# Sparse attention: the penalty of unselected blocks carried by the rows of the keys' low part

## What was changed

The low halves of the selected keys' `kL` are no longer a copy of the low part: its rows 64 to 79 now hold the block pattern. A new tile `qP` holds, for four heads at a time, the queries' high part in rows 0 to 63 and the penalty of the 16 blocks in rows 64 to 79, the same for each head. The second product of a selected piece runs over these 80 rows and adds the penalty too; the third product is gone. The product of the queries' low part with the keys' low part is no longer part of the selected scores. ScalarE fills `qP` with two copies (four heads each) and writes the penalty to it in one copy of 16 x 512; VectorE writes the low part of the selected keys once instead of twice.

```diff
 # keys, stage before
+                        if br == 0:
+                            dve.tensor_tensor(kL[0][0:64, cols], bank[6 + n % 2][0:64, 0:m * P], kH[0][0:64, cols].bitcast(F32),
+                                              ALU.subtract).then_inc(kl, 2)
+                            return
                         for p0 in (0, 64):
-                            dve.tensor_tensor(kL[br][p0:p0 + 64, cols], bank[6 + n % 2][0:64, 0:m * P], kH[br][0:64, cols].bitcast(F32),
+                            dve.tensor_tensor(kL[1][p0:p0 + 64, cols], bank[6 + n % 2][0:64, 0:m * P], kH[1][0:64, cols].bitcast(F32),
                                               ALU.subtract).then_inc(kl, 1)
 # tiles
-            expandb = at("expandb", X + 77, [NSEL, S], BF16)
+            qP = at("qP", X + 77, [64 + NSEL, NH // 2, P], F32R)
-            penT = at("penT", X + 74.6875, [NSEL, P], BF16)
+            SECOND_HALF = units.index(("slc", NH // 2 - 1)) + 1
 # TensorE, scores
                         pe.matmul(dst, qS[:, h, :], kH[br][:, cols], start=True, stop=False)
-                        masked = kind == "slc" or a == 0
-                        last = pe.matmul(dst, qS[:, h, :], kL[br][:, cols], start=False, stop=not masked)
                         if kind == "slc":
-                            last = pe.matmul(dst, penT[:, :], expandb[:, cols], start=False, stop=True)
-                        elif a == 0:
+                            if n == first_piece[u]:
+                                pe.wait_ge(qp_ok, 1 + h // (NH // 2))
+                            last = pe.matmul(dst, qP[:, h % (NH // 2), :], kL[0][0:64 + NSEL, cols], start=False, stop=True)
+                        else:
+                            last = pe.matmul(dst, qS[:, h, :], kL[1][:, cols], start=False, stop=a != 0)
+                        if kind == "win" and a == 0:
                             last = pe.matmul(dst, identb[:, :], windowb[:, :], start=False, stop=True)
 # ScalarE
                     if u == "pen":
-                        act.copy(penT[:, :], b[0:NSEL, 0:P]).then_inc(t_out, 1)
+                        act.copy(qP[64:64 + NSEL, :, :], with_dim(b[0:NSEL, 0:P], 1, NH // 2)).then_inc(t_out, 1)
...
+                def high_halves(n):
+                    act.copy(qP[0:64, :, :], qS[0:64, n * (NH // 2):(n + 1) * (NH // 2), :].bitcast(F32)).then_inc(qp_ok, 1)
+
+                high_halves(0)
                 act.wait_ge(ex_in, 16)
-                act.copy(expandb[:, :], expandf[:, :]).then_inc(ex_ok, 1)
+                act.copy(kL[0][64:64 + NSEL, :], expandf[:, :]).then_inc(ex_ok, 1)
...
+                    if s == SECOND_HALF:
+                        act.wait_ge(scores_full, first_piece[SECOND_HALF])
+                        high_halves(1)
```

More of the change, by code:

```diff
@@ L1306, in sparse_attention @@
             LAST_TABLE_USE = {h: units.index(("slc", h)) for h in range(NH)}
-            ex_ok = sem("d_expand")
+            ex_ok, qp_ok = sem("d_expand"), sem("d_q_and_pen")
+            SECOND_HALF = units.index(("slc", NH // 2 - 1)) + 1
             scores_full, added, max_ok, pre_exp, exp_out, cmp_p, pen_ok = (
```

## What the kernel has to compute

```python
_, sel = lax.top_k(score, top_n)                 # 8 of 16 blocks, per query, the same for all heads
k_sel = ks_blk[b_ix, g_ix, sel].reshape(...)
s = jnp.einsum('bqgrd,bqgld->bqgrl', qi, k_sel).astype(f32) * scale    # 8 heads, width 64
s = s + bias_tab[_rel_bucket(dist), g_ix]...
p = _masked_softmax(s, (dist >= 0)[:, :, :, None, :])
o_slc = jnp.einsum('bqgrl,bqgld->bqgrd', p.astype(v_sel.dtype), v_sel)
```

## Where the time went without the edit

| | |
|---|---|
| time, median of 3 runs | 564.14 us (562.9 to 564.69) |
| the profiled execution's own time | 565.43 us |
| its span, slowest core (core 6) | 563.6 us |
| spans of the eight cores | 558.5 to 563.6 us |
| granted TensorE clock, mean of the eight cores | 0.981 to 0.994 |
| TensorE busy | 525.6 us, 93% |
| VectorE busy | 358.5 us, 64% |
| ScalarE busy | 304.3 us, 54% |
| selected score pieces | 16, from 278.94 us to about 361 us |

### One profiled run, no edit

The page is one execution under the profiler, slowest core; times in us unless marked ns, Lnnn a source line. Parts: engine busy times, 40 slices in busy tenths (PEclk is TensorE's granted clock), DMA queues, the critical chain, the costliest instruction groups (busy, mean ns, idle before and its releaser), DMA issues.

```text
span 563.6 us, 7007 instructions; the slowest of 8 cores (558.5 to 563.6 us)
## 1 busy us (share of the span) xinstructions
PE 525.6 (93%) x2637; PEld 427.2 (76%) x2637; DVE 358.5 (64%) x459; ACT 304.3 (54%) x430; POOL 108.6 (19%) x56
## 2 busy tenths in 40 slices
PE   1999997899999999999999999989898898999997
PEld 1998865676887888777787878678687677788886
DVE  3945798332342913936364456516999898999993
ACT  4915882726220233242152447667786858888881
POOL 1000000000000946656333116881000000000000
PEclk9999999799999999999899999998999979999999
DMA  8950625397421521322051218856597989999980
GB/s 211 326 192 2 185 77 169 109 349 271 143 83 39 140 75 61 131 76 74 1 164 61 76 50 242 272 183 197 158 324 247 265 260 306 313 336 331 316 308 37
DMA packets 30605, 100.89 MB, mean 179 GB/s; under 512 B 5787, under 2 KB 6043, under 8 KB 30572
## 3 DMA queue, kind: packets, MB, share of 16 engines
q1 hardware_dynamic: 30572, 100.45, 56.2%
HBM read 98.79 MB, written 0.60 MB: 176 GB/s over the span
## 4 chain that ended last, share of the span: by engine, by line
PE 41%; DVE 9%; ACT 4%; issue 2%; ACTq 0%; DVEq 0%
PE bank L289 27%; DVE wl L266 5%; PE bank L1413 4%; PE bank L1398 2%; PE bank L1372 1%; ACT wh L254 1%; PE bank L1374 1%; PE bank L1664 1%; PE bank L1376 1%; PE bank L1688 1%; PE bank L1885 1%; DVE ssp L1784 1%; ACT pT L1474 1%; ACT sB L1496 0%; DVE mtmp L1974 0%
## 5 line engine op out<-in xcount | busy, mean ns | idle before, releaser
L254 ACT CAST wh<-stage 128x1024 fp32r<-128x1024 f32 (+1 forms) x144 | 147.0, 1045 | 72.2 <-PE bank L289 56.7
L266 DVE TENSOR_TENSOR wl<-stage,wh 128x1024 fp32r<-128x1024 f32 (+1 forms) x128 | 151.4, 1214 | 53.1 <-ACT wh L254 51.6
L289 PE MATMUL bank<-wh,hH 128*128 128x512 f32 (+2 forms) x272 | 109.9, 404 | 16.5 <-DVE hL L819 11.5
L289 PE MATMUL bank<-wl,hH 128*128 128x512 f32 (+2 forms) x272 | 104.7, 385 | 0.0
L289 PE MATMUL bank<-wh,hL 128*128 128x512 f32 (+2 forms) x272 | 104.5, 384 | 0.0
L266 POOL TENSOR_TENSOR wl<-stage,wh 128x1024 fp32r<-128x1024 f32 x32 | 77.6, 2439 | 37.5 <-ACT wh L254 36.4
L252 POOL TENSOR_TENSOR wh<-stage,one 128x1024 fp32r<-128x1024 f32 x15 | 29.1, 1940 | 236.3 <-POOLq L516 181.4
L289 PEld LDWEIGHTS bank<-wh,hH 128*128 128x128 f32 x272 | 52.9, 194 | 28.4 <-DVE hL L819 11.5
L289 PEld LDWEIGHTS bank<-wl,hH 128*128 128x128 f32 x272 | 52.6, 193 | 9.2
L289 PEld LDWEIGHTS bank<-wh,hL 128*128 128x128 f32 x272 | 53.2, 195 | 6.8
L289 PE MATMUL bank<-hH,wh 128*128 128x512 f32 x128 | 51.4, 402 | 0.0
(11 more groups left out here) (316 smaller groups left out, 849.5 us busy)
## 6 DMA issues: line engine op xcount, KB each, us to landing
stage<-w_up SPq DMA_DIRECT2D x32, 512.0 KB, 8.4
stage<-w_down SPq DMA_DIRECT2D x32, 512.0 KB, 12.1
stage<-w_mg SPq DMA_DIRECT2D x24, 512.0 KB, 5.0
xt<-xt SPq DMA_DIRECT2D x8, 512.0 KB, 11.9
stage<-w_gv SPq DMA_DIRECT2D x8, 512.0 KB, 10.2
stage<-w_gk SPq DMA_DIRECT2D x8, 512.0 KB, 7.8
stage<-w_sk SPq DMA_DIRECT2D x8, 512.0 KB, 3.4
stage<-w_sv SPq DMA_DIRECT2D x8, 512.0 KB, 3.5
```

Source lines behind the costliest of these rows:

```text
L254: ins = eng.copy(dst, src)
L266: eng.tensor_tensor(WL[x_.part][:, :, 0:n], staged(x_), WH[x_.part][:, :, 0:n].bitcast(F32), ALU.subtract).then_inc(w_low[x_.part], 1)
L289: last = pe.matmul(dst, lhs, rhs, start=(j == 0 and n == 0), stop=(j == g.nslots - 1 and n == 5))
```

## Measured

The edit saved 1.2% of the run time.

The changed kernel takes a median of 562.83 us over four runs, against 564.41 us for the kernel before in its four. Two of its four runs fell into a state in which the cores of a die run at a lower clock (568.34 and 596.39 us), so the runs without it are compared, 557.18 and 557.32 us and one more of 556.81 us: their ratio to the runs of the kernel before is 0.9875, 95% interval 0.9851 to 0.9899. That is 7.1 us less, between 5.7 and 8.4. The forecast was 559.1 us, in a range of 556.8 to 562.3.

The account below looks back on a forecast made before the run. The prediction took TensorE to bound the sparse stage and summed 6.6 - 0.3 - 0.8 + 0.4 = 5.9 us; with some lost at the stage's end, it expected 5 us to arrive: 559.1 us, range 556.8 to 562.3.

Parts of the forecast that it names:

- TensorE bounds the stage, so its time per piece counts in full: Sparse stage, 280 to 340 us: TensorE always busy, VectorE and ScalarE have slack, so a selected piece's TensorE cost counts fully.
- A change of type between bf16 and fp32r costs 0.1 us on top: Selected pieces' products: same-type neighbours are 0.23 us apart, around the bf16 product 0.33 and 0.31; type change costs about 0.1.
- Each of the 16 pieces saves 0.41 us, 6.6 us in all: Selected pieces on TensorE: without the bf16 product, 0.33 + 0.31 - 0.23 = 0.41 us less each, 6.6 us over 16.
- TensorE will wait for the exponent for about 0.8 us at the first heads: First two selected units, products ahead of the penalty: TensorE arrives before the exponent and waits about 0.8 us.
- The longer copy of the penalty costs 0.3 us: ScalarE's penalty copy, on which TensorE waits: 16 x 512 instead of 16 x 128, 0.59 against 0.26 us, 0.3 more once.
- ScalarE's copies of the queries' high part cost nothing: Copies into `qP` fall into idle time of ScalarE, with no cost counted in the sum.
- VectorE's two saved subtractions bring 0.4 us: Ahead of the sparse stage, VectorE saves two subtractions of 0.68 us, worth perhaps 0.4 us.
- About 0.9 us are lost to waits for weights near 350 us: End of the sparse stage, transfer share 0.98: the last two heads' gain, some 1.6 us, may partly become waits for weights.

## Looking back

### Why the prediction came true in size, and which step of it was wrong

The main cause of the gain: the penalty's own products left TensorE, and with them the delays that their 16 rows put on both sides. TensorE sets the pace of the sparse stage, and from the first selected product to the first `sqT` product of the next stage all eight cores went from 101.7 or 101.8 us to 95.3. With nothing but those 16 products left out of the kernel before, the stretch took 95.2 us, and on another chip the kernel took 563.13 us against 572.19 for the kernel before; on the four cores of that chip with the higher granted clock (0.98 in both kernels) the mean span fell by 6.2 us (559.5 to 553.3).

The time of about 557.2 us lies in the forecast range (556.8 to 562.3), but the forecast gain of 5 us was short of the 7.1 measured.

- **TensorE bounds the stage, so its time per piece counts in full.** Right, but for what a wait took back. A selected unit (two pieces) went from 1.97 to 1.04 us for the first head, and from 1.84 to 0.94 for a later one (352.78 to 354.62 us before, 348.23 to 349.17 after): about 0.91 us, over 8 heads 7.3 us.
- **A change of type between bf16 and fp32r costs 0.1 us on top.** This step was wrong. With the third product still in bf16 but padded with zeros to 128 rows, it and the fp32r product behind it passed in 0.45 us, without a delay, and the stretch fell by 3.5 us. In fp32r over 16 rows the delays stayed and the stretch grew by 1.8 us. So of the 6.5 us that leaving out the products takes off the stretch, 3.5 us were the delays of the 16 rows and 3.0 us (98.2 - 95.2) the products themselves, net of waits. That the wrong cause left the forecast's number whole was luck: the distances were taken from the trace, and the product left with its rows and its type at once. How the engine makes the delay is not shown. The Trainium skill, TensorEngine Tiling (Array Packing), Key Properties, says "Mode switching requires drain", where a mode is how many rows and columns a tile of the array has. If a 16-row product is run in such a smaller tile, which no run here shows directly, then by that rule it pays on entry and exit whatever its type; the distances agree (0.33 and 0.31 us in bf16, 0.33 and 0.43 in fp32r, against 0.23 for full products).
- **Each of the 16 pieces saves 0.41 us, 6.6 us in all.** Too small by 0.7. Entry and exit of the 16-row product took 0.33 + 0.31 us, but the product behind it was also late with its successor: from one to the other 0.34 us passed where it is now 0.23, so a piece saves 0.46 us on average. The first four transposes behind a unit pass faster too, in 0.44 us instead of 0.49 at the first head; if the other heads are alike, that is another 0.4 us.
- **TensorE will wait for the exponent for about 0.8 us at the first heads.** Right in kind: the waits for it went from 0.5 to 1.6 us in all on core 0, so 1.1 us more. 7.3 + 0.4 - 1.1 = 6.6 us, against 6.4 to 6.5 measured for the stretch.
- **The longer copy of the penalty costs 0.3 us.** Right: 0.57 us for 16 x 512 where 16 x 128 took 0.26. From the start of the stage to the first selected product, seven cores took 30.6 to 30.7 us before and seven take 31.0 after.
- **ScalarE's copies of the queries' high part cost nothing.** Right to 0.1 us: the stretch takes 95.3 us with them and 95.2 us in the kernel before without the third products, which has none.
- **VectorE's two saved subtractions bring 0.4 us.** They brought 0.2 us: with the second writing of the low part put back into the changed kernel, the path ahead of the stage grew from 22.6 or 22.7 to 22.8 or 22.9 us, as before.
- **About 0.9 us are lost to waits for weights near 350 us.** Not seen. A later selected head kept its 0.9 us, and on core 6 TensorE stood idle no longer at this end of the stage: 0.9 us in 340 to 370 us before and in 330 to 360 us after. The rise of the transfers to their full share moved from the slice at 350 to that at 340 us.

On the path that the order of TensorE's work sets, this makes 0.2 + 6.4 - 0.3 = 6.3 us, which lies inside the interval of the measured gain (5.7 to 8.4). The clock may have added to it. The stretch from the first `sqT` product to the transposes of the merged branches took 67.6 to 67.7 us on one kind of core and 69.0 to 69.4 on the other, in both kernels. Seven of eight cores were of the long kind in the profiled execution before, and four after, which is 0.65 us in the mean. Core 6, the slowest in both, changed its kind: of the 8.1 us between its two spans (563.6 and 555.5), 6.5 lie in the selected stretch and 1.7 here. The beginning of this stretch on core 0 shows the difference, in the columns engine busy (PE, PEld, VectorE, ScalarE, GpSimd), granted clock, DMA share and GB/s, before (69.4 us in all, with the part at the low clock below) and then after (67.7 us):

```profile
375.40:395.40 20.00, 18.98 (x95) 15.98 (x95) 15.53 (x20) 15.56 (x21) 2.40 (x2) 0.91 0.57 174
376.10:379.50 3.40, 3.40 (x16) 3.21 (x15) 1.62 (x2) 3.12 (x5) 1.70 (x1) 0.50 0.66 172
```

```profile
368.50:388.50 20.00, 17.80 (x96) 14.65 (x97) 17.13 (x23) 17.17 (x23) 2.38 (x2) 1.00 0.58 196
```

A granted clock of 0.50 means that the engine ran at 1.2 GHz instead of 2.4. TensorE had just waited 2.5 us for `sqT`, but it did so in the kernel after as well (2.5 us on core 0), where the clock stayed at 1.00. Why one core of a kernel falls and another doesn't, and whether the change shifts the odds, one profiled execution can't say; it stays open.

### What to carry to other kernels

Look at the distances on both sides of a small product, not at its duration: here the delays of 16 products over 16 rows took 3.5 us and the products themselves 3.0. Where a full product has rows to spare, put the small one's rows there; where it doesn't, padding it with zeros to all 128 rows is worth a try, as it took 3.5 us off this stage. Only 16, 80 and 128 rows were measured; between 16 and 80 no run shows where the delay ends. Where ScalarE or VectorE works one unit behind TensorE, expect a part of the gain to come back as a wait: here 1.1 of 7.3 us, at the second selected head.

### What the runs showed of the hardware that was not expected

- A product over 16 rows between products over 128 takes 0.33 us to enter and 0.31 us (bf16) or 0.43 us (fp32r) to leave, where full products in a row are 0.23 us apart; over 80 rows in fp32r it is 0.23, and over 128 rows in bf16 0.24 to enter and 0.45 for it and the next together. The weight load of the 16-row product, 0.09 us in bf16 and 0.18 in fp32r, starts with its product and not 0.2 us ahead. The Trainium skill, TensorE: Matmul & The Clock Gate, Why this matters for your kernels, has "K=32 single mm = same time as K=128"; for the streaming the distances here don't contradict it, but with its delays the product cost about 0.46 us instead of 0.23.
- The eight cores repeat a stretch of 100 us to within 0.1 us (95.3 us on all eight), though the slowest core's total differs from run to run by over 1 us. For an effect of less than 1%, such a stretch between two marks tells more than the total: padding the product to 128 rows gave 3.5 us there and 2.6 us between medians, and leaving it out 6.5 us there and 9.1 us between medians.
- On the chip of the experiments the last long stretch, the products of the MLP, took 69.8 to 70.1 us on cores 0 to 3 and 75.0 to 76.0 on cores 4 to 7 in the same execution of one kernel (the changed one, with the low part of the selected keys written twice). For core 6, the changed kernel on the first chip, and then this one on the other chip, with two parts of the stretch:

```profile
471.30:541.20 69.90, 69.25 (x321) 57.08 (x320) 67.29 (x65) 57.62 (x64) 0.00 (x0) 1.00 0.95 321
```

```profile
471.60:546.70 75.10, 75.10 (x322) 62.19 (x320) 68.09 (x65) 58.14 (x64) 0.00 (x0) 0.89 0.88 297
...
485.00:500.00 15.00, 15.00 (x70) 12.39 (x69) 13.76 (x13) 11.80 (x14) 0.00 (x0) 1.00 1.00 340
501.00:516.00 15.00, 15.00 (x63) 12.57 (x62) 12.68 (x12) 10.65 (x12) 0.00 (x0) 0.81 1.01 337
```

The granted clock there is 0.89 with TensorE busy all the time; it was 1.00 from 485 to 500 us and 0.81 from 501 to 516, so that fall doesn't follow from a pause of TensorE's own. The stretch makes up 5.2 of the 5.5 us between the two spans of core 6 (561.0 and 555.5 us).
